# GpSimd makes both halves of the output weights, the rounded copy included, in place of ScalarE's roundings

**Profile.** One profiled execution on the slowest core, in us unless ns is written; L12 is line 12 of the kernel. 1 busy time (PEld: TensorE's weight loads), 2 busy tenths in 40 slices (PEclk: granted clock), 3 DMA queues, 4 the chain that ended last, 5 costly groups with the idle time before them and its releaser, 6 DMA issues.

```text
span 213.8 us, 3330 instructions; the slowest of 8 cores (212.2 to 213.8 us)
## 1 busy us (share of the span) xinstructions
PE 194.0 (91%) x1122; PEld 166.5 (78%) x1122; DVE 156.3 (73%) x348; ACT 134.8 (63%) x279; POOL 117.4 (55%) x135
## 2 busy tenths in 40 slices
PE   0399999999999999989999999999999987999980
PEld 0299999999888977848878888868999876788650
DVE  3369999585669999999899999726657495545452
ACT  2569999186584895626544324885967689954132
POOL 2224332357819699999999919950423303982011
PEclk9999999999999999999999999999999999999996
DMA  4998898721631076295651650000153200560002
GB/s 75 228 333 265 222 278 250 202 94 52 182 112 49 17 194 188 67 311 154 207 171 54 213 129 2 0 0 3 42 159 98 82 20 0 141 153 3 0 2 98
DMA packets 13681, 25.91 MB, mean 121 GB/s; under 512 B 2272, under 2 KB 3424, under 8 KB 13664
## 3 DMA queue, kind: packets, MB, share of 16 engines
q1 hardware_dynamic: 13664, 25.70, 41.8%
HBM read 25.17 MB, written 0.52 MB: 120 GB/s over the span
## 4 chain that ended last, share of the span: by engine, by line
PE 38%; POOL 5%; ACT 3%; issue 3%; DVE 3%; POOLq 0%; DVEq 0%
PE psum L840 7%; PE psum L845 7%; PE psum L847 7%; PE psum L846 7%; PE psum L1039 5%; POOL wlo L431 5%; PE psum L1005 2%; PE psum L1018 1%; PE psum L1019 1%; PE psum L1118 1%; ACT phi L564 1%; DVE plo L1178 1%; ACT yhi L564 1%; ACT whi L554 1%; DVE sm L1397 1%
## 5 line engine op out<-in xcount | busy, mean ns | idle before, releaser
L431 POOL TENSOR_TENSOR wlo<-wraw,whi 128x512 fp32r<-128x512 f32 x56 | 70.7, 1295 | 38.8 <-ACT whi L554 36.9
L845 PE MATMUL psum<-whi,uhi 128*128 128x512 f32 (+1 forms) x128 | 50.8, 397 | 1.5 <-POOL wlo L431 1.4
L846 PE MATMUL psum<-wlo,uhi 128*128 128x512 f32 (+1 forms) x128 | 49.0, 383 | 0.0
L847 PE MATMUL psum<-whi,ulo 128*128 128x512 f32 (+1 forms) x128 | 49.0, 383 | 0.0
L554 ACT ACTIVATE whi<-wraw 128x512 fp32r<-128x512 f32 (+1 forms) x62 | 36.5, 625 | 9.5 <-DMA wraw<-wrest 9.3
L1336 DVE TENSOR_SCALAR_CACHE_REDUCE hits<-score,cand 128x1024 uint8<-128x1024 f32 x31 | 39.6, 1279 | 1.0
L845 PEld LDWEIGHTS psum<-whi,uhi 128*128 128x128 f32 x128 | 24.2, 189 | 8.0 <-POOL wlo L431 4.3
L847 PEld LDWEIGHTS psum<-whi,ulo 128*128 128x128 f32 x128 | 24.2, 189 | 4.0
L846 PEld LDWEIGHTS psum<-wlo,uhi 128*128 128x128 f32 x128 | 24.3, 190 | 3.3
L473 POOL TENSOR_TENSOR flo<-fraw,fhi 128x516 fp32r<-128x516 f32 x8 | 10.5, 1311 | 20.8 <-ACT fhi L591 20.8
L1178 DVE TENSOR_TENSOR plo<-psum,phi 128x512 fp32r<-128x512 f32 x16 | 11.1, 691 | 11.4 <-PE psum L847 5.7
(11 more groups left out here) (225 smaller groups left out, 431.7 us busy)
## 6 DMA issues: line engine op xcount, KB each, us to landing
wraw<-wrest SPq DMA_DIRECT2D x56, 256.0 KB, 3.3
xraw<-xt SPq DMA_DIRECT2D x7, 512.0 KB, 8.5
fraw<-wfirst SPq DMA_DIRECT2D x8, 258.0 KB, 6.3
wraw<-wkeys SPq DMA_DIRECT2D x6, 224.0 KB, 6.5
xraw<-xt SPq DMA_DIRECT2D x2, 256.0 KB, 5.5
caus<-caus SPq DMA_DIRECT2D x1, 512.0 KB, 5.0
h<-xrows SPq DMA_DIRECT2D x1, 512.0 KB, 4.7
fgain<-fgain SPq DMA_DIRECT2D x1, 512.0 KB, 6.5
```

The lines of the kernel that those rows point to most:

```text
L431: g.tensor_tensor(split_of(c, 1)[:, k, 0:CHUNK_W[c]], raw, hi, ALU.subtract).then_inc(s_wlo, 1)
L845: te.matmul(dst, xh, wh, start=first, stop=False, **kw)
L846: te.matmul(dst, xh, wl, start=False, stop=False, **kw)
L847: return te.matmul(dst, xl, wh, start=False, stop=last, **kw)
```

**Starting point.**

| | before |
|---|---|
| median of 3 runs | 215.93 us (215.34 to 216.26) |
| the profiled execution's own time | 215.62 us |
| span in the profile, slowest core | 213.8 us |
| busy: TensorE / VectorE / ScalarE / GpSimd | 194.0 / 156.3 / 134.8 / 117.4 us |
| granted TensorE clock, mean of a core | 0.990 to 0.997 |
| GpSimd `wlo` (L431), 56 of 128x512 | 70.7 us, mean 1295 ns |
| ScalarE `whi` (L554), 62 | 36.5 us, mean 625 ns |

**Computes.**

```python
u = rmsnorm(h, norm_in_gain)
qa, ka, va, za, qb, ckv, zb, iq, ik, iw = split_columns(u @ w_in)      # w_in is 1024 x 2948
o_a = dilated_mixture(rope(qa), rope(ka), va)                          # 8 heads of 64
y_a = rmsnorm(o_a * silu(za), branch_norm_gain_a)
o_lat = indexed_sparse_attention(rope(qb), rope(ckv_n @ w_uk), ckv_n, iq, ik, iw)   # top 256 keys
y_b = rmsnorm(einsum('bshc,hcd->bshd', o_lat, w_uv) * silu(zb), branch_norm_gain_b)
h = h + concatenate([y_a, y_b]) @ w_out                                # w_out is 1024 x 1024
out = rmsnorm(h, final_norm_gain)
```

**Change tried.** The 16 roundings of the output weights leave ScalarE's program. GpSimd runs `split` in place of `lows` for these chunks: for each of the 8 steps of a chunk it waits for the load, copies `wraw` into `whi`, and then subtracts. The waits that let each chunk overwrite its buffer (for `C_OUT0` the last unit of V, for `C_OUT1` the last values and the last transpose of A) move with it.

```diff
-CHUNK_BEFORE = {C_ZA: C_FIRST, C_ZB: C_ZA, C_V: C_ZB, C_QA: C_K, C_QB: C_QA, C_OUT0: C_V}
+CHUNK_BEFORE = {C_ZA: C_FIRST, C_ZB: C_ZA, C_V: C_ZB, C_QA: C_K, C_QB: C_QA}
...
+            def split(c, k0=0, k1=KT):
+
+                for k in range(k0, k1):
+                    n = STREAM.index(c) * STEPS + k
+                    _, _, raw, loaded, count = stream(n)
+                    pool.wait_ge(loaded, count)
+                    if k == 0 and c == C_OUT0:
+                        pool.wait_ge(s_proj, LAST_UNIT[C_V] + 1)
+                    elif k == 0:
+                        pool.wait_ge(s_pv, HA)
+                        pool.wait_ge(s_tr, USE_AT[("P", HA - 1, 1)] + 1)
+                    g.tensor_copy(split_of(c, 0)[:, k, :], raw).then_inc(s_whi, 1)
+                    w_low(n)
+
...
-            lows(C_OUT0)
+            split(C_OUT0)
...
-            lows(C_OUT1, 0, 4)
+            split(C_OUT1, 0, 4)
             y_rstd(0)
-            lows(C_OUT1, 4)
+            split(C_OUT1, 4)
             y_rstd(1)
...
             exps(4)
-            w_high(out0)
             p_copy(3)
             exps(5)
-            w_high(out0 + 1)
...
             for j in range(T):
                 pb_high(0, j)
                 if j == YA_J:
                     y_high(("ya",), 0, 4)
                 if j - 1 in SCORES_J:
                     exps(SCORES_J[j - 1])
-                if j in (4, 5):
-                    w_high(out0 + 2 + j)
-                if OUT1_J <= j:
-                    w_high(out1 + j - OUT1_J)
             act.wait_ge(s_on, 2)
             y_squares(0, oa[:, :])
             for j in range(T):
                 pb_high(1, j)
                 if j == LAG_B - 1:
                     latent_out(0)
-                if j < STEPS - (T - OUT1_J):
-                    w_high(out1 + T - OUT1_J + j)
```

More of the change, by code:

```diff
@@ L91 @@
 SCORES_J = {0: 12, 1: 13, 2: 14, 3: 15}
-OUT1_J = 5
 UV_J = 2
@@ L550, in w_high @@
                     act.wait_ge(s_proj, LAST_UNIT[CHUNK_BEFORE[c]] + 1)
-                elif k == 0 and c == C_OUT1:
-                    act.wait_ge(s_pv, HA)
-                    act.wait_ge(s_tr, USE_AT[("P", HA - 1, 1)] + 1)
                 a.activation(split_of(c, 0)[:, k, 0:CHUNK_W[c]], raw, ACT.Copy).then_inc(s_whi, 1)
@@ L731, in p_copy @@
                 bank_copy(("P", head, 0), pt[head % 2][:, 0:512], tbank(("P", head, 0)))
-            out0 = STREAM.index(C_OUT0) * STEPS
             p_copy(0)
@@ L747, in _ @@
             p_copy(5)
-            w_high(out0 + 2)
             exps(8)
             p_copy(6)
-            w_high(out0 + 3)
             exps(9)
             p_copy(7)
-            w_high(out0 + 4)
             exps(10)
             exps(11)
-            w_high(out0 + 5)
             def y_squares(b, src):
@@ L776, in latent_out @@
                 a.activation(olat[:, :], psum[:, B_VALUES[gr], :], ACT.Copy, scale=kvcol[:, 0:1]).then_inc(s_ol, 1)
-            out1 = STREAM.index(C_OUT1) * STEPS
             for j in range(T):
```

**Forecast.** The prediction took TensorE to set the time from 143 us on. Earlier matmuls of block 5 (0.5 us) and block 6 (some 0.4 us) gave 0.9 us: 215.93 - 0.9 = 215.0 us, between 214.1 and 216.2.

**After the run.** The kernel needs nearly the same time, 0.37% less.

The changed kernel takes 214.81 us (214.11 to 216.22, 20 runs), the kernel before 215.67 us (215.08 to 217.13, 20 runs beside it). The ratio is 0.9963, with a 95% interval of 0.9947 to 0.998: faster by 0.37%, which is 0.8 us; the two medians are 0.86 us apart. In the experiments further down, three of the 35 runs of the kernel before and one run of the kernel with only the order changed took 230 to 236 us, with cores at a granted clock of 0.82 to 0.94, and every median and ratio leaves these four out.

The account below looks back on a forecast made before the run.

Parts of the forecast that it names:

- Few roundings out of sixteen count: ScalarE, output weights: 16 roundings of about 0.63 us leave, 10 us in all; only two, 0.52 and 0.65 us, count.
- The first term: Group 1 of B, block 5: without roundings ahead, `phi`, `plo` and the matmuls of 181.31 us come 0.5 us sooner.
- The second term: Block 6: its parts are ready before TensorE's transposes end, removing some 0.4 us idle; matmuls of 182.84 start near 181.95.
- TensorE is dense behind that: After block 6's matmuls: TensorE is dense again, after the 0.9 us gain.
- the tail: End of the kernel: the latent copy, the gates and the norms, claimed to be untouched.
- GpSimd has the room: GpSimd, free at 143.1 us: at 2.6 us a step, `C_OUT0` done by 164 us, `C_OUT1` by 194, first use near 202.
- the strongest way to a slower kernel: Busy GpSimd slows VectorE's masks and subtractions through shared memory: 10% on about 20 us, 217 us; slower by over 0.5%: 0.08.

**Why the prediction was right.**

The main cause, stated outright: before, ScalarE's roundings of the output weights stood between its last exponential of B and the copies `phi` of blocks 5 and 6 (blocks of B's first group), which TensorE's next matmuls need, and that held TensorE up for 0.9 us. With all 16 roundings kept on ScalarE and only ten of them moved behind the `phi` copies of the next group, the kernel took 214.92 us against 215.68 us, a ratio of 0.9962, where the change itself has 0.9963 (214.81 against 215.67 us).

The time alone would not show that the forecast was right. It was 215.0 us, a gain of 0.9 us counted from 215.93 us; the gain was 0.86 us, counted from 215.67 us. The forecast's range of 214.1 to 216.2 us would have held a kernel that gained nothing as well. What bears the forecast out is the distance between two events of one core, below.

- **Few roundings out of sixteen count.** The forecast was that of ScalarE's 10 us only 0.9 us lies on the path. This held. The rounding group of ScalarE fell from 36.5 to 26.3 us, and the kernel gained 0.86 us. With the first six roundings alone given to GpSimd the kernel took 215.79 us beside 215.68 us, a ratio of 0.9993. The forecast also said that only two roundings count, the two that the chain of waits names. ScalarE's timeline has three there, one ahead of block 5's `phi` and two ahead of block 6's; no run took these last two apart, so how many of them counted is open.
- **The first term, 0.5 us.** Block 5's matmuls were to start 0.5 us sooner. TensorE's wait ahead of them went from 0.96 to 0.44 us, and is 1.0 and 0.4 us on all eight cores. With that one rounding back in front of block 5's `phi` and the others still moved, the wait was 0.96 us again and the kernel took 215.54 us (ratio 0.998).
- **The second term, 0.4 us.** Block 6's matmuls followed block 5's by 1.53 us before, and were to follow without a wait. They follow by 1.16 us, which is three matmuls and a block's transposes. With the put-back rounding ahead of block 5 they still follow by 1.15 us, so this term, 0.37 us by these starts, stands by itself.
- **TensorE is dense behind that, and the tail stays.** The forecast let nothing of the gain be lost later. From the last values matmul of A to the first product with the value weights it took 20.0 to 20.1 us before and 19.1 to 19.2 after, on all eight cores; from there on, the last such product came 14.2 to 14.3 us later in both. Nothing was given back. The Trainium skill, "Perfetto Trace Analysis", section "Optimization Strategy", advises to look at the gaps on the engine that limits the stretch and find what blocks it there; this case bears that out, as the gap of 0.96 us led to the roundings in front of `phi`, and ScalarE had the same 16 roundings in the run that only reordered them.
- **GpSimd has the room, and more than forecast.** GpSimd was to make the copies in time. A step (a copy and a subtraction) was bounded at 2.6 us by taking the copy to be as dear as the subtraction. It measured 0.61 us for the copy and 1.28 for the subtraction, 1.91 us a step. On the core shown the first half of the weights was made by 159.4 us, not 164, and the second by 191.4, not 194. This term was sized too large, on the safe side, and the sum doesn't hold it. With every copy made twice the kernel still took 215.07 us (ratio 0.9966).
- **GpSimd's traffic doesn't slow VectorE here.** That was the strongest way to a slower kernel, priced at 217 us. With twice the copies, VectorE's masks took 1219 and 954 ns and `plo` 690 ns, against 1219, 954 and 691 before. The Trainium skill, "SBUF — State Buffer", section "Who interferes with whom", says that a VectorE instruction with at most one input in SBUF and outside the two-port modes does not contend with GpSimd. By that rule these instructions, which read PSUM and one SBUF tensor, were safe, and the trace agrees. An instruction of VectorE with both inputs in SBUF wasn't put to the test.

One thing the forecast did not say: the changed kernel and the one with only the order changed can't be told apart (ratios 0.9963 and 0.9962), so the copy on GpSimd has no measurable worth by itself. The early loads and ScalarE's free time in A's attention changed no time that these runs can show.

**What to carry to other kernels.**

Background work that is interleaved by hand on a helper engine is free where that engine waits for the bottleneck anyway, and costs up to its full length where the bottleneck waits for that engine: here one rounding of 0.64 us, which moved what follows it by 0.52 us, cost those 0.52 us, and the pair behind it, 1.04 us, cost 0.37 us. So look up the few gaps of the limiting engine first, and move what stands on the chain in front of them; here a new order on the same engine gave all that the move to another engine gave. And when a gain is below the spread of the runs, measure the distance between two events of the same core: it repeated within 0.1 us where whole executions spread over 2 us.

**What was not expected.**

- GpSimd's copy of 128x512 from float32 to fp32r took 0.61 us, no more than ScalarE's rounding of the same tile (0.62 us), while its subtraction of two such tiles took 1.28 us.
- The cores of one execution reach the first values matmul of A up to 2.7 us apart (144.2 to 146.9 us after the change), and from there they run alike: the stage of A takes 21.0 to 21.2 us and the stretch behind it differs by 0.1 us. It is this spread, and not the work of the last 70 us, that decides which core is the slowest. Where it comes from was not tried.
- ScalarE's busy time fell by 7.6 us (134.8 to 127.2) though the sixteen roundings sum to 10.2 us: its instructions overlap in the trace (one that takes 0.62 us is followed 0.52 us later by the next), and the overlap counts once. By an estimate from these two figures that is 16 x 0.1 = 1.6 of the 2.6 us.
- TensorE still waits 0.44 us in the same place. The chain now names the four roundings of A's gated output (`yhi`) and the last exponential ahead of block 5's `phi`. Moving these was not tried.
